# A running maximum for the gates' exponentials, and four reorderings, in an eight-core mixer and feed-forward layer

### What is the reference?

```python
def step(carry, inp):
    C, n, m = carry
    b = jnp.cumsum(lf, axis=-1)
...
    m_t = jnp.maximum(inter, dmat.max(-1))
    w_intra = jnp.exp(dmat - m_t[..., None])
...
    h = num / jnp.maximum(jnp.abs(den), jnp.exp(-m_t))[..., None]
    b_last = b[..., -1]
    g = b_last[..., None] - b + li
    m_new = jnp.maximum(b_last + m, g.max(-1))
    w_old = jnp.exp(b_last + m - m_new)
    w_k = jnp.exp(g - m_new[..., None])
    C = w_old[..., None, None] * C + jnp.einsum('bhs,bhsd,bhse->bhde', w_k, kc, vc)
...
log_f = jax.nn.log_sigmoid(gates[:, :, 1] + b_f)
...
x = layer_norm(ALPHA * x + g1 * mixer_out(ya, hb, o_pre, mix_norm_g[l], w_out[l]), ln1_g[l], ln1_b[l])
f_x = conv_ffn(x * (1 + sc2) + sh2, w_up[l], ffn_conv_w[l], ffn_conv_b[l], w_down[l], rows)
x = layer_norm(ALPHA * x + g2 * f_x, ln2_g[l], ln2_b[l])
```

### Which lines change?

In the slots the gates' exponents are now taken relative to a running maximum (`m_run`, `m_ctx`): a transpose, a row maximum, a diagonal and a matmul by ones spread the maximum over the partitions, for every block and once for the own tokens. Softplus is computed as max(-x, 0) + ln(1 + exp(-|x|)). The SiLU of each head is issued one head later, and the steps of the gate chain and of the state lie at other heads. At the end of the own part the first state matmuls stand ahead of the row broadcast and the last modulation column. The addition of epsilon moves from GpSimd to VectorE. At the loop's end the first two units of the up projection are issued inside the loop's last passes, in other PSUM banks.

```diff
 # TensorE
+        def max_T(b):
+
+            pe.wait_ge(s_gin, b + 1)
+            pe.transpose(PB[7][0:4, 256:384], m_part, ident).then_inc(s_mxT, 1)
+
+        def max_spread(b):
+            pe.wait_ge(s_mxd, b + 1)
+            pe.matmul(PB[7][:, 228:232], lhsT=ones[0:4, :], rhs=m_diag[0:4, 0:4], start=True, stop=True).then_inc(s_mxb, 1)
...
+                if n and h == 3:
+                    state_mm(n - 1)
                 if h < GT[n]:
                     v_mm(n, h)
+                if h == 0 and n in B_FIRST:
+                    max_T(BLOCK_OF[n])
                 if h == 1 and n in B_FIRST:
+                    max_spread(BLOCK_OF[n])
+                if h == 2 and n in B_FIRST:
                     slot_sums(BLOCK_OF[n])
-                if n and 2 * h < GT[n - 1]:
-                    k_T(n - 1, h)
+                if h == 3 and n == NG - 1:
+                    pe.wait_ge(s_gm[0], 1)
+                    pe.transpose(PB[7][0:8, 384:512], m_part8, ident).then_inc(s_gm[6], 1)
+                if n and h in (1, 2) and 2 * h <= GT[n - 1]:
+                    k_T(n - 1, h - 1)
...
-                if n and h == 2:
-                    state_mm(n - 1)
+        pe.wait_ge(s_gm[7], 1)
+        pe.matmul(PB[7][:, 128:136], lhsT=ones[0:8, :], rhs=m_diag, start=True, stop=True).then_inc(s_gm[8], 1)
         gate_sums(0, NT, 8)
...
-        pe.wait_ge(s_m3, 8)
-        bcast_row(0, diag1, 6)
         pe.wait_ge(s_kto, NT)
...
         kv_mm(0)
+        pe.wait_ge(s_m3, 8)
+        bcast_row(0, diag1, 6)
         pe.wait_ge(s_bce, 1)
         for j in range(1, NT - 1):
             kv_mm(j)
...
+        def up(u):
+            fc, g = u // 4, u % 4
...
+            if u == 0:
+                pe.wait_ge(s_h2T, 8)
+                pe.wait_ge(s_hr, NT)
+            elif u == 1:
+                pe.wait_ge(s_h2T, 16)
+                pe.wait_ge(s_zt, NT - 1)
...
+            if p >= NT + 1 and p < NT + 3:
+                up(p - NT - 1)
 # ScalarE, slots
-                k_silu(n, h)
-                if h == 2 and n in B_FIRST:
+                if h:
+                    k_silu(n, h - 1)
+                elif n:
+                    k_silu(n - 1, 3)
+                if h == 0 and n in B_FIRST and n:
+                    slot_gates(BLOCK_OF[n])
+                if h == 3 and n in B_FIRST:
                     slot_weights(BLOCK_OF[n])
-                if h == 2 and n == NG - 1:
+                if h == 3 and n == NG - 1:
                     own_softplus()
 # VectorE, slots
+            dve.reduce_max(out=m_part, in_=g_li[:, 0:nt, :].rearrange("p a b -> p b a"), axis=AX.X)
+            dve.tensor_scalar(out=g_rl[:, 0:nt, :], in0=g_nf[:, 0:nt, :], scalar1=-1.0, scalar2=0.0, op0=ALU.mult, op1=ALU.max)
+            dve.scalar_tensor_tensor(out=g_nf[:, 0:nt, :], in0=g_nf[:, 0:nt, :], scalar=-1.0, in1=g_nf[:, 0:nt, :], op0=ALU.mult, op1=ALU.max).then_inc(s_gin, 1)
...
+            V.inc(dve.reduce_max(out=m_col[0:n], in_=src, axis=AX.X))
+            dve.wait_ge(V.sem, V.n)
+            dve.tensor_scalar_mul(out=m_diag[0:n, 0:n], in0=ident[0:n, 0:n], scalar1=m_col[0:n]).then_inc(done, 1)
...
+                V.inc(dve.tensor_tensor(out=m_dec, in0=m, in1=PB[7][:, 224:228], op=ALU.subtract))
+                dve.wait_ge(V.sem, V.n)
+                V.inc(dve.tensor_tensor(out=m, in0=m_dec, in1=PB[7][:, 228:232], op=ALU.max))
+                dve.wait_ge(V.sem, V.n)
+                dve.tensor_tensor(out=m_dec, in0=m_dec, in1=m, op=ALU.subtract)
 # VectorE, own part: v_stats (and the same in ya_stats, with the GpSimd additions gone)
-            ins.then_inc(s_mvg, 1)
+            V.inc(ins)
+            dve.wait_ge(V.sem, V.n)
+            dve.tensor_scalar_add(out=rstd[:, r:r + 4], in0=mv[:, r:r + 4, 1], scalar1=EPS).then_inc(s_mvg, 1)
...
-        mod3_add(7)
-        dve.wait_ge(s_m3, 8)
+        dve.wait_ge(s_m3, 7)
...
-        dve.wait_ge(s_ksl, NK0 + 32)
-        diag_rows(16, diag1)
...
+            if j == 0:
+                dve.wait_ge(s_ksl, NK0 + 32)
+                diag_rows(16, diag1)
             state_step(j)
             if j == 0:
+                mod3_add(7)
+
+                dve.tensor_scalar_max(out=GW[:, 1, :, :], in0=GW[:, 1, :, :], scalar1=1e-30)
```

More of the change, by code:

```diff
@@ L155, in build_nc @@
     mhalf = gsm[:, 400:408]
+    ms = sb("ms", [128, 64])
+    m_run, m_dec, m_ctx, m_fwd = [ms[:, i * 4:i * 4 + 4] for i in range(4)]
+    m_own, m_shift = ms[:, 16:24], ms[:, 24:32]
+    m_part, m_part8 = ms[:, 32:36], ms[:, 36:44]
+    m_col, m_tmp = ms[:, 44:45], ms[:, 45:49]
+    m_diag = ms[0:8, 49:57]
+    s_own = ms[:, 24:32]
     GW = PA[:, 2064:3088].rearrange("p (a b c) -> p a b c", a=8, b=NT)
@@ L175, in build_nc @@
     g_tot = gsm[:, 264:268]
+    g_rl = gsm[:, 336:400].rearrange("p (a b) -> p a b", b=4)
     eE = [gsm[:, 272 + i * 32:304 + i * 32].rearrange("p (a b c) -> p a b c", a=4, b=4) for i in range(2)]
@@ L288, in build_nc @@
     s_sz = sem("state_ready")
-    s_gm = [sem("gate_chain%d" % i) for i in range(5)]
+    s_gm = [sem("gate_chain%d" % i) for i in range(9)]
+    s_mxT = sem("gate_maxima_transposed")
+    s_mxd = sem("gate_maxima_diagonal")
+    s_mxb = sem("gate_maxima_spread")
     s_mvg = sem("gv_moments")
@@ L528, in gate_sums @@
             gf = GW[:, 5, 0:nt, 0:ncol]
-            pe.wait_ge(s_gm[1], g + 1)
+            pe.wait_ge(s_gm[5], g + 1)
             for h in range(ncol // 4):
@@ L564, in slot_sums @@
             nt = B_NT[b]
-            pe.wait_ge(s_gnf, b + 1)
+            pe.wait_ge(s_gli, b + 1)
             pe.matmul(PB[7][:, 160:160 + nt * 4], lhsT=triL, rhs=g_nf[:, 0:nt, :], start=True, stop=False)
@@ L785, in out_mm @@
                 pe.wait_ge(s_yT, c + 1)
-                if c:
+                if c == 0:
+                    pe.wait_ge(s_wsc, 8)
+                elif c < NT - 1:
                     pe.wait_ge(s_zt, c)
                 else:
-                    pe.wait_ge(s_wsc, 8)
+                    pe.wait_ge(s_hr, NT)
             for k in range(8):
-                mm = pe.matmul(PB[hlf], lhsT=yTq[c % 2][:, k, :], rhs=w_out[:, k, hlf * 512:(hlf + 1) * 512], start=(k == 0), stop=(k == 7))
+                mm = pe.matmul(PB[hlf if c < NT - 1 else 4 + hlf], lhsT=yTq[c % 2][:, k, :], rhs=w_out[:, k, hlf * 512:(hlf + 1) * 512], start=(k == 0), stop=(k == 7))
             if hlf:
@@ L803, in x1_T @@
             mm.then_inc(s_ftr, 1)
+        def up(u):
+            fc, g = u // 4, u % 4
+            if g == 0:
+                pe.wait_ge(s_wup[fc % NWU], 32 * (fc // NWU + 1))
+            if u == 0:
+                pe.wait_ge(s_h2T, 8)
+                pe.wait_ge(s_hr, NT)
+            elif u == 1:
+                pe.wait_ge(s_h2T, 16)
+                pe.wait_ge(s_zt, NT - 1)
+            elif u == 2:
+                pe.wait_ge(s_h2T, 2 * NT)
+            elif u == 3:
+                pe.wait_ge(s_zt, NT)
+            for w in range(2):
+                if u >= 4:
+                    pe.wait_ge(s_ta, 2 * (u - 4) + w + 1)
+                for k in range(8):
+                    mm = pe.matmul(PB[2 * ((u + 3) % 4) + w], lhsT=w_up[fc % NWU][:, w, k, :], rhs=h2T[:, k, g * 512:(g + 1) * 512], start=(k == 0), stop=(k == 7))
+                mm.then_inc(s_up, 1)
         scores(0)
@@ L820, in pe_prog @@
                 out_mm(p - 2, 1)
[L823 to L834, removed]
+            if p >= NT + 1 and p < NT + 3:
+                up(p - NT - 1)
+        for u in range(2, NUNIT):
+            up(u)
         def down(i):
             q = i + 1 if i else 0
-            b = 2 * (q % 4)
+            b = 2 * ((q + 3) % 4)
             pe.wait_ge(s_gT, 4 * (NFC - 1) + i // 4 + 1)
@@ L855, in pe_prog @@
         pe.wait_ge(s_ta, 2 * (NUNIT - 3) + 2)
-        bcast_row(1, zq[2], 2)
+        bcast_row(1, zq[2], 0)
         for i in range(1, NT):
@@ L891, in own_exps @@
             act.activation(out=GW[:, 1, :, :], in_=bb, func=AF.Exp, bias=LN_KSCALE)
+            act.activation(out=s_own, in_=m_shift, func=AF.Exp)
             act.activation(out=GW[:, 3, :, :], in_=bl, func=AF.Exp).then_inc(s_gm[4], 1)
@@ L908, in slot_weights @@
                 act.wait_ge(s_stt, 2 * n + 2)
-            act.activation(out=g_w[b % 2][:, 0:nt, :], in_=g_li[:, 0:nt, :], func=AF.Exp)
-            act.activation(out=g_dec[b % 2], in_=PB[7][:, 224:228], func=AF.Exp, scale=-1.0).then_inc(s_gw, 1)
+            ins = act.activation(out=g_w[b % 2][:, 0:nt, :], in_=g_li[:, 0:nt, :], func=AF.Exp)
+            if b >= 2:
+                ins = act.activation(out=g_dec[b % 2], in_=m_dec, func=AF.Exp)
+            ins.then_inc(s_gw, 1)
         def k_center(n, h):
@@ L914, in k_center @@
             act.wait_ge(s_kps, e + 1)
+            if e >= 3:
+                act.wait_ge(s_ksl, e - 2)
             act.activation(out=ktap[e % 3][:, 0:W], in_=PB[e % 2][:, 0:W], func=AF.Identity, bias=qkb[:, 4 + h:5 + h],
@@ L939, in act_prog @@
                     v_ev(n, h)
-                k_silu(n, h)
```

(114 more changed lines are left out.)

7 lines of the change are left out of this document (1 added, 6 removed).

### Where does the old version spend its time?

One profiled execution on the slowest core, in us unless ns is written; L12 is line 12 of the kernel. 1 busy time (PEld: TensorE's weight loads), 2 busy tenths in 40 slices (PEclk: granted clock), 3 DMA queues, 4 the chain that ended last, 5 costly groups with the idle time before them and its releaser, 6 DMA issues.

```text
span 1266.5 us, 21009 instructions; the slowest of 8 cores (1258.1 to 1266.5 us)
## 1 busy us (share of the span) xinstructions
PE 1053.2 (83%) x6470; PEld 532.9 (42%) x6470; DVE 826.8 (65%) x1882; ACT 618.4 (49%) x1181; POOL 650.9 (51%) x601
## 2 busy tenths in 40 slices
PE   1668999999988988963347777699999999999995
PEld 0134455464543443432234454344444444444442
DVE  2024565656588778786758886377777777845655
ACT  0036665545444444534658999666566566510000
POOL 3058438043037767573734776555555555435554
PEclk9888998989999999995558999799999999999998
DMA  9948965130015043252213774144464455232322
GB/s 189 235 141 251 215 206 200 68 104 31 2 34 180 30 158 104 80 163 103 67 64 105 182 204 149 67 58 51 52 72 52 51 64 62 47 120 100 134 100 84
DMA packets 110318, 138.63 MB, mean 109 GB/s; under 512 B 55296, under 2 KB 62720, under 8 KB 110208
## 3 DMA queue, kind: packets, MB, share of 16 engines
q1 hardware_dynamic: 52688, 113.56, 27.4%
q0 software_dynamic: 55504, 23.06, 15.7%
q10 hardware_dynamic: 2016, 0.67, 0.3%
HBM read 137.24 MB, written 23.07 MB: 127 GB/s over the span
## 4 chain that ended last, share of the span: by engine, by line
PE 58%; DVE 14%; ACT 10%; issue 10%; DMA 4%; POOL 2%; DVEq 0%; POOLq 0%; ACTq 0%; another core or an unknown queue 0%; SPq 0%
PE pball L833 23%; PE pball L851 11%; PE pball L580 6%; PE pball L589 5%; PE pball L642 4%; DMA s_arena<-w_ada 3%; ACT s_arena L1070 3%; PE pball L521 2%; DVE s_arena L1327 2%; DVE s_arena L1325 2%; ACT s_arena L1052 1%; ACT s_arena L1032 1%; PE pball L649 1%; POOL s_arena L1623 1%; DVE s_sty L1314 1%
## 5 line engine op out<-in xcount | busy, mean ns | idle before, releaser
L833 PE MATMUL pball<-s_arena 128*128 128x512 bf16 x1344 | 293.1, 382 | 2.0 <-ACT s_arena L1070 2.0
L833 PEld LDWEIGHTS pball<-s_arena 128*128 128x128 bf16 x1344 | 132.1, 98 | 162.8 <-issue 6.1
L1560 POOL TENSOR_SCALAR s_arena<-s_arena,s_mod 128x512 bf16<-128x512 f32 (+1 forms) x144 | 110.8, 788 | 162.0 <-PE pball L589 62.7
L851 PE MATMUL pball<-s_arena 128*128 128x512 bf16 x672 | 145.4, 379 | 0.9 <-DMA s_arena<-w_down 0.9
L1108 ACT ACTIVATE s_xt<-pball,s_fcb,s_fcw 128x512 f32<-128x512 f32 x112 | 87.1, 778 | 82.6 <-PE pball L833 82.6
L1670 POOL TENSOR_TENSOR s_arena<-s_xt 128x512 bf16<-128x512 f32 x56 | 71.2, 1272 | 98.9 <-ACT s_xt L1099 98.9
L1501 DVE SCALAR_TENSOR_TENSOR s_xt<-pball,s_fcw,s_xt 128x504 f32<-128x504 f32 x112 | 82.7, 739 | 57.7 <-ACT s_xt L1108 57.4
L642 PE MATMUL pball<-s_arena 128*128 128x512 bf16 x512 | 116.4, 379 | 3.5 <-ACT s_xt L952 3.0
L580 PE MATMUL pball<-s_arena 128*128 128x512 bf16 (+1 forms) x448 | 110.5, 395 | 1.2 <-DVE s_arena L1208 1.2
L589 PE MATMUL pball<-s_arena 128*128 128x512 bf16 x416 | 103.7, 394 | 0.0
L1204 DVE SCALAR_TENSOR_TENSOR s_arena<-pball,s_cwk,s_arena 128x511 f32<-128x511 f32 (+1 forms) x56 | 39.9, 712 | 93.8 <-ACT s_arena L915 93.0
(11 more groups left out here) (208 smaller groups left out, 2083.7 us busy)
## 6 DMA issues: line engine op xcount, KB each, us to landing
s_arena<-xoT SPq DMA_DIRECT2D x12, 2048.0 KB, 10.2
s_arena<-w_ada SPq DMA_DIRECT2D x64, 256.0 KB, 3.7
s_arena<-w_up POOLq DMA_DIRECT2D x42, 256.0 KB, 4.8
s_arena<-w_ada SPq DMA_DIRECT2D x4, 2048.0 KB, 40.1
s_arena<-xT SPq DMA_DIRECT2D x4, 2048.0 KB, 8.6
s_xt<-x SPq DMA_DIRECT2D x16, 512.0 KB, 4.5
x1s<-s_arena SPq DMA_DIRECT2D x16, 512.0 KB, 2.7
s_arena<-x1s SPq DMA_DIRECT2D x16, 512.0 KB, 3.7
```

Of the source, the lines that this page charges most:

```text
L833: mm = pe.matmul(PB[2 * (u % 4) + w], lhsT=w_up[fc % NWU][:, w, k, :], rhs=h2T[:, k, g * 512:(g + 1) * 512], start=(k == 0), stop=(k == 7))
L851: mm = pe.matmul(PB[b + hlf], lhsT=gT[fc][:, i * 128:(i + 1) * 128], rhs=w_dn[fc][:, hlf * 512:(hlf + 1) * 512], start=(fc == 0), stop=(fc ...
L1560: ins = pool.tensor_scalar(out=hTs[sl % 2][:, k, g * W:(g + 1) * W], in0=xin[:, k, :], scalar1=mod[:, 8 + k, vec:vec + 1], scalar2=mod[:, ...
```

### How long did it take before?

| what | value |
|---|---|
| time, median of 3 runs | 1267.67 us (1267.67 to 1270.57) |
| the profiled execution, time / span of its slowest core | 1268.42 us / 1266.5 us |
| TensorE / VectorE / ScalarE / GpSimd, busy share | 83% / 65% / 49% / 51% |
| slots, context groups (73 to 110 us): TensorE busy | 24.5 of 37 us, granted clock 0.80 |
| slots, the rest (110 to 345 us): TensorE busy | 225.7 of 235 us |
| own projections, second group (400 to 453 us): TensorE / VectorE busy | 46.7 / 42.5 of 53 us |
| state chain (585 to 632 us): TensorE busy | 12.6 of 47 us, granted clock 0.50 |
| end of the attention loop (785 to 810 us): TensorE busy | 14.0 of 25 us, granted clock 0.77 |
| up projection (810 to 1098 us): TensorE busy | 288 of 288 us |
| line 833, up matmuls x1344 | 293.1 us busy |

### What happened to the run time?

Change in run time: +3.5%.

The change makes the kernel slower: the ratio of its time to the time before is 1.0346, with a 95% interval of 1.0216 to 1.0477. It rests on two runs of the change, 1305.0 and 1322.93 us; in the other two, 1342.12 and 1344.98 us, the granted clock of some cores was lower, down to 0.88, and they are left out of the comparison.

The account below looks back on a forecast made before the run. TensorE was taken to set the end almost everywhere, waiting at four places. Terms of minus 11.5 plus 13 us, less a little for the clock, were taken as minus 1.5 us: 1266 us, within 1255 to 1276.

Parts of the forecast that it names:

- the longer gate chain: Slots: the gate chain gains three crossings between engines; plus 5 us, put on the short context groups.
- the end of the own part: First state matmuls go ahead of the modulation column and broadcast, the second step still waits: about minus 3 us.
- the loop's end: Two up units of 3.5 us each run in the tail's gap, about 2.5 of 7 us come back: minus 4.5 us.
- epsilon: Own groups: GpSimd is freed of additions, 32 small operations go on busy VectorE: plus 1 us.
- the later SiLU: Slots: it should remove about 4 of the 7.1 us of waits for the SiLU.
- the added small matmuls: Slots: added transposes and small matmuls, some 0.5 us in each of eight blocks: plus 4 us.
- a loss in just these four blocks: Slower case: lengthened gate chain also holds the four full groups that are their own block, 2 us each: 1275 us.
- the clock: Whole kernel: the clock should fall less often where TensorE idles less; a little taken off the sum.
- +3 us there: Before the own projections: softplus comes a head later and needs one more VectorE step, plus 3 us.

### Why was the prediction wrong?

The prediction was about 1266 us, no clear difference, and at most 1276 us; the profiled execution took 1305.0 us. The step that failed is the term for the longer gate chain in the slots: it put +5 us on the two context blocks and nothing on the four blocks of one full group, which lost 23.0 us. The terms for the end of the own part and the loop's end had the right mechanism; epsilon was mis-sized, and the later SiLU gained nothing.

**The main cause.** The forecast gave the slots +5 us: it charged the longer gate chain to the two short context blocks only, +5 us, and set the added small matmuls, +4 us, against waits that the later SiLU would save, -4 us. The slots lost 41.4 us (269.0 to 310.4 us). The context blocks took 3.5 us more, near the term, but in part by luck: the wait for the weights that it named fell there from 7.5 to 5.3 us, and a wait of 4.2 us for the gate sums came new. The larger part is where ScalarE computes the gate weights. The change moves that step from the third head of a group to the fourth, behind the eviction of the group's last V matmuls and a SiLU. The next block's gate matmuls wait for it, and where a block is one group of 512 tokens they stand on TensorE right behind those V matmuls. So TensorE stood 3.0 to 3.1 us at the end of each of these four blocks, where it had not waited before, and ran at a lower granted clock behind it. With this one step moved ahead of the eviction, and nothing else, the slots took 285.3 us: 25.1 of the 41.4 us came back, 21.2 of them in these four blocks (84.3 us before, 107.3 us with the change, 86.1 us with the step moved), and the ratio to before fell from 1.0346 to 1.0110.

The forecast had named a loss in just these four blocks as its other side, at 2 us in each, but left it out of its sum and gave it another reason, the length of the chain. At the block end shown in the traces the chain was done in time, 2.27 us before the last V matmuls ended; the forecast did not follow the new program order of ScalarE to the one instruction that releases the gate matmuls. It also left out the table load of 1.28 us in that path and the clock behind the gap: for the clock it took off about 3 us over the whole kernel (its terms add up to +1.5 us, its forecast to -1.5 us), while in the slots the granted clock fell from 0.94 to 0.90. "ScalarE: Activation LUTs", section "What ACT_TABLE_LOAD costs", in the Trainium skill gives such a load about 1283 ns, and the trace agrees; it adds about 1380 ns of drain, and the trace shows none: the exponential starts at 165.14 us, 0.01 us behind the load.

**What the maximum itself costs.** With all its work kept, but the weights taken without it and the gate steps at their old heads, the slots took 282.2 us; without the maximum 270.0 us. Of these 12.2 us, 4.6 lie between the last slot matmul and the first own matmul, where the gate sums of the own tokens wait for the later softplus and the maximum. The forecast had +3 us there, and +4 us for the small matmuls of the blocks, which came out at 7.6 us with VectorE's steps and the longer softplus. These terms were right in kind. So the 41.4 us are 25.1 (the place of the weights), 12.2 (work of the maximum), 1.0 (270.0 against 269.0 us before) and 3.1 left (285.3 - 282.2), which no run splits further.

**The later SiLU.** The forecast was -4 us; with the reorderings alone the slots gained nothing (270.0 against 269.0 us). The 7.1 us of waits for the SiLU went away, but TensorE then waited 8.8 us for VectorE's weighting of K, which the reordering had moved too; before the change that wait was 0.3 us.

**Epsilon.** The forecast was +1 us; putting the addition back on GpSimd alone brought the own part from 222.8 to 217.7 us, so it cost 5.1 us. The cost per step was mis-sized: in the groups TensorE waits for VectorE's convolution taps (25.6 us in all, 20.8 us with the addition back on GpSimd), so most of the 7.5 us that the 32 steps took on VectorE shows in the time. The own part is 3.2 us longer than before even then; that remainder was not traced to a cause.

**The end of the own part.** The forecast was -3 us. The first state matmul came 5.5 us sooner and the state matmuls took 1.8 us longer, since the broadcast now stands between their first and second step: -3.7 us. This was right.

**The loop's end.** The forecast was -4.5 us, the stage gained 9.3 us. The mechanism was right; the size was off in two terms. The forecast set the 7 us of the two units against a tail longer by 2.5 us, from a wait of 1.36 us ahead of the last transposes; that was the first of four such waits (1.36, 1.75, 2.92 and 1.75 us), and the units fill some of them. On core 0 the stretch from the last output matmul to the last eviction grew only from 12.8 to 14.1 us. And the clock is worth nearly 3 us here: before, the granted clock was 0.70 on average in the tail and the up matmuls started at half clock; with the two units in the tail it was 1.00 throughout. No run changes this place alone, so the link rests on the two traces. Windows of core 0 over the first 3.5 us of the up stage before the change (the stretch; the busy us of TensorE, its weight loads, VectorE, ScalarE and GpSimd, each with its instructions; the granted clock, the DMA share and GB/s):

```profile
809.90:813.40 3.50, 3.45 (x9) 1.28 (x10) 0.00 (x0) 0.00 (x0) 2.92 (x2) 0.50 0.00 0
```

and, behind the tail, after it:

```profile
853.00:856.50 3.50, 3.42 (x16) 1.58 (x17) 2.78 (x5) 2.61 (x4) 3.20 (x2) 1.00 0.00 0
```

Nine matmuls passed in the one and sixteen in the other, in the same 3.5 us. The first 43 up matmuls took 12.28 us before; at the later pace of 49 in 10.74 us they would take 9.4 us.

### What carries over to other kernels?

Where a step of one engine releases a step of another, look at what stands ahead of it in its own engine's program order, not only at when its inputs are ready: here the exponent was ready before the last V matmuls began, and the weights came 3 us after they had ended, behind an eviction and a SiLU that held nothing up when they were put behind the weights. A stage in which TensorE is busy 96% of the time has no room for such a wait, and each one may cost twice, once as idle time and once in the clock behind it: moving the step took 13.5 us of idle time and 7.8 us of busy time out of the four blocks. Before moving small steps to another engine to shorten a chain, ask which engine ends the waits in that stage: 32 small steps on the engine that does, 7.5 us in all, cost 5.1 us here.

### What did the runs show of the hardware?

The clock makes a gap dearer than it looks. Behind 3.14 us of idle time and 0.99 us of gate matmuls of 8 columns, eight K matmuls took 3.57 us at a granted clock of 0.50; behind the same gate matmuls without the gap they took 1.89 us at 1.00. But a gap is not needed for it. In the kernel before the change, four times as many gate matmuls in a row, with no idle time around them, were followed by K matmuls at a granted clock of 0.50 as well:

```profile
267.82 3.44 PE L547 MATMUL pball<-s_wgb,s_arena 128*128 128x8 bf16 x128
271.13 3.57 PE L580 MATMUL pball<-s_arena 128*128 128x512 bf16 x8
```

There TensorE was busy without a break before its clock fell. Filling a gap pays twice in the same way: two up units of 3.62 us put into the loop's tail also spared the first up matmuls their 2.9 us at half clock.
